# Hybrid convolution and attention layer on eight cores: query projection moved behind keys and values, attention filled with pointwise and partial output products

## What was changed

All 32 query tiles are computed directly behind keys and values, normed, and stored to a DRAM scratch `q_s`, from which a pair's queries are loaded beside its keys. The pointwise projection leaves its place before attention. Attention now has a fixed fill in every iteration, four matmuls in the first 64 iterations and three in the other 128: first the 32 pointwise tiles, then 48 of the 64 output tiles with the convolution half only (8 of the 16 matmuls), whose sums with the residual go to a DRAM scratch `part_s` in f32. As `hT` is not needed then, both branches' mixed tiles stay in SBUF (`mixa`, `mixb`). The output computes 16 whole tiles, and for the other 48 the attention half, adding the partial sums that are loaded through 20 buffers. The multiplication by the gate moves from VectorE to GpSimd for all but the last pair.

```diff
+    q_s = dt_s("q_s", [8, 128, 2048])
+    part_s = nc.dram_tensor("part_s", [48, 128, 512], F32, kind="Internal").ap()
...
+    def pe_qs(e):
+        for j in range(32):
+            hp, g = j // 4, j % 4
+            if g == 0:
+                e.wait_ge(*T.at(f"wk{hp}", 1))
+            e.wait_ge(*T.at("kTo", (7, j + 4) if j < 4 else ("q", j - 4)))
+            for c in range(16):
+                m = e.matmul(bank(KB[j % 4]), lhsT=wk[hp][:, c, :], rhs=hT[:, c, g * 512:g * 512 + 512], start=(c == 0), stop=(c == 15))
+            m.then_inc(*T.up("kproj", ("q", j)))
+            if j:
+                pe_qnorm(e, j - 1)
...
     def sp_keys(e, hp):
         e.dma_start(out=kT[hp % 2][:], in_=kT_s[hp].rearrange("p (g n) -> p g n", g=4)).then_inc(*T.dma(f"kT{hp % 2}", hp))
+        e.dma_start(out=qb[hp % 2][:], in_=q_s[hp].rearrange("p (g b n) -> p g b n", g=4, b=4)).then_inc(*T.dma(f"qb{hp % 2}", hp))
...
+    def part_at(n):
+        return 64 + (8 * n + 7) // 3 + 2
+
+    def sp_part(e, n):
+        if n == 0:
+            sp_parx(e, 0)
+            sp_parx(e, 1)
+        e.wait_ge(*T.at("pot", n))
+        if n + 2 < 48:
+            sp_parx(e, n + 2)
+        e.dma_start(out=pair(part_s[n]), in_=ot[n % 4]).then_inc(*T.dma(f"ost{n % 4}", ("p", n)))
...
+    def sp_parx(e, n):
+        e.dma_start(out=xr[n % 2][:], in_=rows(xres, n // 16, n % 16)).then_inc(*T.dma(f"xr{n % 2}", n))
...
+    def pe_fill(e, a, b):
+        for m in range(a, b):
+            n, c = m // 8, m % 8
+            if n < 32:
+                g, co = n // 8, n % 8
...
+                if c == 0:
+                    e.wait_ge(*T.at(*(("ya", n - 2) if n >= 2 else ("sum", n))))
+                x = e.matmul(bank(6 + n % 2), lhsT=pww[:, c, co * 128:co * 128 + 128], rhs=scm[c][:, g], start=(c == 0), stop=(c == 7))
...
+            else:
+                n -= 32
+                cb, tt = n // 16, n % 16
+                if c == 0:
+                    e.wait_ge(*T.at(*(("pot", n - 2) if n >= 2 else ("ya", 30 + n))))
...
+                x = e.matmul(bank(6 + n % 2), lhsT=sga[c][:, tt // 4, 128 * (tt % 4):128 * (tt % 4) + 128], rhs=woa[cb][:, c, :],
+                             start=(c == 0), stop=(c == 7))
...
+    def fill_end(it):
+        return 4 * it + 4 if it < 64 else 256 + 3 * (it - 63)
...
     def pe_attn(e):
         for it in range(NIT + 2):
             if it < NIT:
                 pe_scores(e, it)
-            if GAP[it]:
-                j, k = GAP[it]
-                pe_q(e, j, 8 * k, 8 * k + 8)
-            if it - 24 * 7 in OUT2:
-                pe_out2(e, OUT2.index(it - 24 * 7))
+                pe_fill(e, fill_end(it - 1) if it else 0, fill_end(it))
             if it >= 2:
                 pe_values(e, it - 2)
-            if it and GAP[it - 1] and GAP[it - 1][1]:
-                pe_qn(e, GAP[it - 1][0])
...
+    FT = [(3, tt) for tt in range(16)] + [(cb, tt) for cb in range(3) for tt in range(16)]
...
+        for n in range(6, 64):
+            cb, tt = FT[n]
...
+            if cb == 3:
+                part_a(n)
+                e.wait_ge(*T.at("mixc", tt // 4))
+            elif tt == 0:
+                e.wait_ge(*T.at(f"wo{WB[cb]}", (cb, 8)))
+            part_b(n, 0, 8)
...
+    def act_out(e):
+        e.wait_ge(*T.at("S", 191))
+        e.wait_ge(*T.at("mixc", 3))
...
+        for n in range(10, 64):
+            if n >= 20:
+                e.wait_ge(*T.at("ot", n - 20))
+            sp_xr(e, n)
```

More of the change, by code:

```diff
@@ L56 @@
 RING = [(n, c) for c in range(8) for n in ("glu", "val")] + [("bg", c) for c in range(8)] + \
-       [("gate", c) for c in range(8)] + [("q", c) for c in range(8)]
+       [("gate", c) for c in range(8)]
 RI = {x: n for n, x in enumerate(RING)}
@@ L171, in build_once @@
     LN_END = pos[0]
[L172 to L186, removed]
+    pos[0] = R1
+    mixa = sb("mixa", [128, 8, 2, 4, 512], BF16)
+    scm = [mixa[:, c, 0] for c in range(8)]
+    sga = [mixa[:, c, 1] for c in range(8)]
+    woa = [mixa[:, :, 0, i] for i in range(3)]
+    pos[0] = R1
+    otv = sb("otv", [128, 8, 2, 4, 256], F32)
+    ot = [otv[:, 2 * i:2 * i + 2, 0, 3] for i in range(4)]
@@ L187, in build_once @@
+    vp1, kT, qb, sg = [None] * 2, [None] * 2, [None] * 2, [None] * 2
+    pos[0] = LN_END
+    xrt = [sb(f"xrt{i}", [128, 512], F32) for i in range(10)]
+    pos[0] = LN_END
     kT[0] = sb("kT0", [128, 4, 1024], BF16)
     qb[0] = sb("qb0", [128, 4, 4, 128], BF16)
-    qb[1] = sb("qb1", [128, 4, 4, 128], BF16)
[L190 to L194, removed]
@@ L195, in build_once @@
-    pt = [sb(f"pt{i}", [128, 1024], BF16) for i in range(3)]
+    kp1 = sb("kp1", [128, 17, 4, 32], BF16)
+    vp1[0] = sb("vp1_0", [128, 17, 128], BF16)
+    assert pos[0] <= R1, pos[0] - R1
+    pos[0] = R2
+    mixb = sb("mixb", [128, 8, 2048], BF16)
+    assert pos[0] <= LN_END
+    MB = lambda hp: mixb[:, (hp + 4) % 8]
+    pos[0] = A0
+    tot = [[sb(f"tot{i}_{h}", [128, 512], F32) for h in range(2)] for i in range(3)]
+    xr = [sb(f"xr{i}", [128, 512], F32) for i in range(2)]
+    assert pos[0] <= R2, pos[0] - R2
@@ L196, in build_once @@
+    pos[0] = SB_BASE
+    xrh = [sb(f"xrh{i}", [128, 512], F32) for i in range(10)]
+    pos[0] = SB_BASE
+    kT[1] = sb("kT1", [128, 4, 1024], BF16)
+    qb[1] = sb("qb1", [128, 4, 4, 128], BF16)
+    vp1[1] = sb("vp1_1", [128, 17, 128], BF16)
+    vcl = [sb(f"vcl{i}", [128, 13, 128], BF16) for i in range(4)]
     sg[0] = sb("sg0", [128, 4, 512], BF16)
     sg[1] = sb("sg1", [128, 4, 512], BF16)
-    tot[0:2] = [[sb(f"tot{i}_{h}", [128, 512], F32) for h in range(2)] for i in range(2)]
-    mxo = [sb(f"mxo{g}", [128, 512], BF16) for g in range(4)]
@@ L200, in build_once @@
[L200 to L213, removed]
+    pt = [sb(f"pt{i}", [128, 1024], BF16) for i in range(3)]
@@ L215, in build_once @@
+    lnr = [sb(f"lnr{i}", [128, 512], F32) for i in range(2)]
+    acc = [sb(f"acc{i}", [128, 4, 4, 16, 8], F32) for i in range(2)]
+    assert pos[0] <= SB_BASE + 2 * 16 * HTW, pos[0]
+    xrf = xrt + xrh
     PP = [nc.alloc_psum_tensor(f"PP{i}", [128, 1024], F32) for i in range(4)]
@@ L250, in pool_program @@
         e.wait_ge(*T.at("hT", (7, 3)))
-        for n in range(4):
+        load_ring(0)
+        for hp in range(8):
+            e.wait_ge(*T.at("kproj", (7, hp)))
+            e.dma_start(out=wk[hp][:], in_=wsm[24 + hp]).then_inc(*T.dma(f"wk{hp}", 1))
+        for n in range(1, 4):
             load_ring(n)
@@ L265, in pool_program, with load_wo, pool_attn @@
         e.dma_start(out=pww[:], in_=pw_d).then_inc(*T.dma("pww", 0))
-        for n in range(RI["gate", 4], RI["q", 4]):
+        for n in range(RI["gate", 4], 32):
             load_ring(n)
+        pool_attn(e)
+    def load_wo(e, slot, key, rows):
+        e.dma_start(out=woa[slot], in_=wo_d[key][:, rows:rows + 8, :]).then_inc(*T.dma(f"wo{slot}", (key, rows)))
+    def pool_attn(e):
         for g in range(4):
@@ L270, in pool_program @@
         for hp in range(8):
-            if 1 <= hp < 5:
-                load_ring(RI["q", hp + 3])
+            if hp in (1, 2):
+                s = 2 * hp - 2
+                e.wait_ge(*T.at("pw", 8 * s + 7))
+                load_wo(e, s, s, 0)
             if hp:
                 gate_inverse(e, hp - 1, 2)
+                mix_b(e, hp - 1, 2)
                 gate_inverse(e, hp - 1, 3)
+                mix_b(e, hp - 1, 3)
             if hp < 7:
@@ L278, in pool_program, with mix_b @@
                     copy_keys(e, hp + 1, g)
-            if hp == 6:
[L280 to L283, removed]
+            if hp == 1:
+                e.wait_ge(*T.at("pw", 15))
+                load_wo(e, 1, 1, 0)
+            if hp == 4:
+                e.wait_ge(*T.at("part", 15))
+                load_wo(e, 0, 3, 0)
+            if hp == 6:
+                e.wait_ge(*T.at("part", 31))
+                load_wo(e, 1, 3, 8)
+            for g in range(2):
+                gate_inverse(e, hp, g)
+                if hp < 7:
+                    mix_b(e, hp, g)
         gate_inverse(e, 7, 2)
         gate_inverse(e, 7, 3)
[L286 to L294, removed]
+        e.wait_ge(*T.at("part", 47))
+        load_wo(e, 2, 0, 8)
+        for i in (1, 2):
+            e.wait_ge(*T.at("oproj", 15))
+            load_wo(e, 2 - i, i, 8)
+    def mix_b(e, hp, g):
+        if hp == 0 and g == 0:
+            e.wait_ge(*T.at("sgst0", 6))
+            e.wait_ge(*T.at("sgst1", 7))
+            e.wait_ge(*T.at("sws0", 6))
+            e.wait_ge(*T.at("sws1", 7))
+        if hp == 4 and g == 0:
+            e.wait_ge(*T.at("pw", 31))
+        e.wait_ge(*T.at("ginv", (hp, g)))
+        e.tensor_tensor(out=MB(hp)[:, 512 * g:512 * g + 512], in0=tot_of(hp, g)[0][:], in1=lnr[g % 2][:], op=ALU.mult
+                        ).then_inc(*T.up("mixb", (hp, g)))
     def taps(e, c):
@@ new lines, in pe_qnorm, with act_qs @@
+    def pe_qnorm(e, j):
+        e.wait_ge(*T.at("ksq", ("q", j)))
+        e.wait_ge(*T.at("kln", ("q", j - 1) if j else (7, 7)))
```

(171 more changed lines are left out.)

200 lines of the change are left out of this document (41 added, 159 removed).

## What the kernel has to compute

```python
D_MODEL = 2048; BATCH = 4; SEQ = 4096; CONV_KERNEL = 31; N_HEADS = 16; HEAD_DIM = 64
DILATED_PATTERNS = ((128, 1), (512, 4), (2048, 16))      # (window, dilation)

def hybrid_layer(x, ...):
    h = rms_norm(x, norm_g)
    a_val, a_glu, a_gate, q, k, v, b_gate = jnp.split(h @ w_in, SPLIT_POINTS, axis=-1)   # 1024 columns each
    u = causal_depthwise_conv(a_val * jax.nn.sigmoid(a_glu), conv_w, conv_b)
    u = jax.nn.silu(layer_norm(u, conv_norm_g, conv_norm_b)) @ conv_pw_w + conv_pw_b     # pointwise projection
    y_a = u * jax.nn.silu(a_gate)
    q = rms_norm(q per head, q_norm_g)
    k = rms_norm(k per head, k_norm_g)
    o = dilated_attention_mixture(q, k, v)   # three patterns, weighted by their softmax denominators
    y_b = o * jax.nn.silu(b_gate)
    return x + jnp.concatenate([y_a, y_b], axis=-1) @ w_out                              # 2048 x 2048
```

## The kernel as it stood

| what | value |
|---|---|
| time, median of 3 runs (range) | 1623.55 us (1622.02 to 1627.74) |
| the profiled execution: span of its slowest core | 1622.8 us |
| spans of the eight cores in it | 1606.9 to 1622.8 us |
| TensorE busy | 1543.7 us (95%) |
| VectorE, ScalarE, GpSimd busy | 625.9, 622.5, 280.1 us |
| TensorE's share of the chain that ended last | 88% |

### Its profile

One profiled execution on the slowest core, in us unless ns is written; L12 is line 12 of the kernel. 1 busy time (PEld: TensorE's weight loads), 2 busy tenths in 40 slices (PEclk: granted clock), 3 DMA queues, 4 the chain that ended last, 5 costly groups with the idle time before them and its releaser, 6 DMA issues.

```text
span 1622.8 us, 27923 instructions; the slowest of 8 cores (1606.9 to 1622.8 us)
## 1 busy us (share of the span) xinstructions
PE 1543.7 (95%) x10572; PEld 772.9 (48%) x10572; DVE 625.9 (39%) x859; ACT 622.5 (38%) x927; POOL 280.1 (17%) x180
## 2 busy tenths in 40 slices
PE   2999999999999999999999999989999997989999
PEld 0444444444445555555444444445555554434444
DVE  2413223413411343333450001467788877321211
ACT  2541542453331022212466312058888887300000
POOL 1012440341302322442000000002222221100000
PEclk8999999999999999999999999999999999989999
DMA  9782344134141343335267831155555448796554
GB/s 244 139 217 68 108 137 143 43 127 143 47 83 36 67 100 84 63 76 94 61 156 159 175 54 39 65 140 118 123 122 123 110 101 198 178 267 172 188 156 130
DMA packets 171393, 196.90 MB, mean 121 GB/s; under 512 B 112384, under 2 KB 132864, under 8 KB 165248
## 3 DMA queue, kind: packets, MB, share of 16 engines
q1 hardware_dynamic: 163344, 155.27, 33.2%
q0 software_dynamic: 7920, 39.85, 15.9%
HBM read 180.86 MB, written 54.07 MB: 145 GB/s over the span
## 4 chain that ended last, share of the span: by engine, by line
PE 88%; ACT 4%; DMA 3%; DVE 2%; issue 2%; SPq 0%; ACTq 0%; DVEq 0%
PE PP L604 14%; PE PP L638 14%; PE PP L445 14%; PE PP L425 14%; PE PP L1200 11%; PE PP L935 7%; PE PP L1041 4%; PE PP L686 3%; ACT pt L1113 3%; PE PP L1005 3%; DMA xr<-xres 2%; PE PP L618 1%; DMA xp<-xT 1%; DVE pt L1153 1%; PE PP L434 1%
## 5 line engine op out<-in xcount | busy, mean ns | idle before, releaser
L425 PE MATMUL PP<-hT,wk 128*128 128x512 bf16 x1024 | 235.5, 384 | 6.8 <-DVE hT L408 6.8
L604 PE MATMUL PP<-hT,ring 128*128 128x416 bf16 x1280 | 229.1, 339 | 0.0
L445 PE MATMUL PP<-wv,hT 128*128 128x512 bf16 x1024 | 223.5, 379 | 0.0
L638 PE MATMUL PP<-hT,ring 128*128 128x512 bf16 x1024 | 221.5, 379 | 0.0
L1113 ACT ACTIVATE pt<-PP 128x1024 bf16<-128x1024 f32 x192 | 188.1, 1019 | 80.6 <-PE PP L1005 80.2
L1200 PE MATMUL PP<-wo,mix 128*128 128x512 bf16 x928 | 202.8, 382 | 8.1 <-DVE ot L1210 8.1
L604 PEld LDWEIGHTS PP<-hT,ring 128*128 128x128 bf16 x1280 | 125.1, 98 | 100.9
L425 PEld LDWEIGHTS PP<-hT,wk 128*128 128x128 bf16 x1024 | 100.9, 99 | 132.7 <-issue 14.9
L445 PEld LDWEIGHTS PP<-wv,hT 128*128 128x128 bf16 x1024 | 100.1, 98 | 122.9 <-issue 3.4
L638 PEld LDWEIGHTS PP<-hT,ring 128*128 128x128 bf16 x1024 | 100.2, 98 | 120.8
L1153 DVE TENSOR_TENSOR pt<-pt,masks 128x1024 bf16<-128x1024 bf16 x192 | 138.7, 737 | 42.0 <-ACT pt L1113 41.3
(11 more groups left out here) (92 smaller groups left out, 1494.3 us busy)
## 6 DMA issues: line engine op xcount, KB each, us to landing
xp<-xT SPq DMA_DIRECT2D x28, 1024.0 KB, 12.9
ring<-wsm POOLq DMA_DIRECT2D x40, 512.0 KB, 8.1
xr<-xres SPq DMA_DIRECT2D x64, 256.0 KB, 3.5
out<-ot SPq DMA_DIRECT2D x64, 256.0 KB, 2.2
kT_s<-kTo SPq DMA_DIRECT2D x16, 512.0 KB, 2.9
v_s<-vst SPq DMA_DIRECT2D x32, 256.0 KB, 3.5
kT<-kT_s SPq DMA_DIRECT2D x8, 1024.0 KB, 9.4
vcl<-v_s SPq DMA_DIRECT2D x32, 256.0 KB, 4.5
```

The source lines that it names most:

```text
L425: m = e.matmul(bank(KB[hp % 4]), lhsT=wk[hp][:, c, :], rhs=hT[:, c, (k % 4) * 512:(k % 4) * 512 + 512], start=(c == 0), stop=(c == 15))
L445: m = e.matmul(bank(6 + cb), lhsT=hT[:, c, t0:t0 + 128], rhs=wv[cb][:, c, :], start=(c == 0), stop=(c == 15))
L604: m = e.matmul(bank(b + n % 2)[:, 0:CH], lhsT=w[:, ck, :], rhs=hT[:, ck, CH * k:CH * k + CH], start=(ck == 0), stop=(ck == 15))
L638: m = e.matmul(bank(g), lhsT=w[:, ck, :], rhs=hT[:, ck, g * 512:g * 512 + 512], start=(ck == 0), stop=(ck == 15))
```

## On the chip

The kernel now needs 0.62% more time.

The changed kernel takes 1.0062 times the time of the kernel before, with a 95% interval of 1.0044 to 1.0080: about 10 us more than 1623.55 us. The median of all seven runs is 1637.42 us.

The account below looks back on a forecast made before the run. The prediction took TensorE, with idle holes, to bound attention and output. Its terms, -9 -8 -3 +9 +12 +3 +3, summed to +7 us, halved for overlapping stalls: 1627 us, between 1602 and 1646.

Parts of the forecast that it names:

- TensorE bounds both stages, and the time follows its idle time: Attention and output: TensorE idle 37.2 of 335 us in attention, output busy 216.4 of 227; no multiplication added or removed.
- The wait of 8.8 us for the query norm goes: Attention: TensorE no longer waits 8.8 us for the query norm on ScalarE; -9 us in the sum.
- the evener fill saves 17 us of waits for exponentials and masks: Attention: evenly spread fill matmuls shorten TensorE's other waits within the 37.2 us idle, by an estimated 17 us.
- Each of 64 evacuations, hidden until now behind eight query matmuls, leaves 0.4 us open, 26 us: Attention: three or four fill matmuls plus scores cover only part of each 1.29 us accumulator bank evacuation; 26 us added.
- the sum had +9: Attention: 26 us of open evacuations against 17 us saved by evener fill, +9 us net.
- Residual tiles behind the keys, queries and value rows of the next pair cost +12 us: Attention's pair changes: small residual tiles of the partial output queue behind the pair's transfers, about 3 us at each of four.
- The output's late tile, -8: Output stage: most of one 8.1 us wait for a late residual tile goes, as 20 residual buffers are filled ahead.
- the clock, -3: Fewer waits and a clock nearer to 1, from 0.98, save another 3 us.
- denser traffic, +3: The denser output traffic costs 3 us.
- The passage to the convolution, +3: Between queries and convolution: the passage from one to the other costs 3 us.
- The sum of +7, halved, since stalls overlap: Whole kernel: all terms add to +7 us, of which half is taken because stalls overlap, giving 1627 us.

## Afterwards

### Why the slowdown was forecast, and why it came out larger

The forecast was 1627 us, slower with a chance of 0.43 against 0.37 for faster; the measured ratio to the kernel before is 1.0062 (1.0044 to 1.0080), about 10 us slower, or some 1634 us. The direction held, and the size, +3.5 us forecast, was a third of the measured one. That the direction held is in part luck, as the terms show: one of 11 us was missing, and two others were 9 us too large.

The main cause of the outcome: the fill of attention comes as three or four matmuls in each of 192 iterations, instead of eight in most of the places where an accumulator group opens. That leaves the evacuations of the two accumulator banks open, for 29.9 us where 6.6 were, and puts 106 more blocks of full-array matmuls between tiled products, about 11 us of busy time. With the same 640 matmuls in blocks of eight at the evacuations and a third buffer for residual tiles, the kernel took 0.9879 of the time before, while with the third buffer alone it took 1.0001; place and number of the blocks are worth 1.2% between these two. With the blocks of eight away from the evacuations it took 1678.13 us, so it is not their number alone. The second cause is late residual tiles: the third buffer alone took the kernel from 1.0062 to 1.0001.

Step by step:

- *TensorE bounds both stages, and the time follows its idle time.* Only in part. Idle time in attention, on the slowest core, was 36.2 us before and 34.7 after; what grew was busy time with no more work in it, by about 11 us.
- *The wait of 8.8 us for the query norm goes, and the evener fill saves 17 us of waits for exponentials and masks.* It held: the 8.8 us are gone, and the 10.2 and 6.6 us of the others became 1.0 in all.
- *Each of 64 evacuations, hidden until now behind eight query matmuls, leaves 0.4 us open, 26 us.* The size held: 63 waits with 29.9 us, of which 26.2 remain with three residual buffers. But not all were hidden before, as 6.6 us stood open in five waits near the end of attention. Against the 15.8 us saved on exponentials and masks that leaves +3.8 us where the sum had +9.
- *Missing from the sum: the number of blocks.* The forecast took a fill matmul as 0.22 us wherever it stands. A block costs about 0.1 us beside its matmuls, and 106 more of them, the 27 norm products of the kernel before counted as blocks, are about 11 us. With 112 blocks fewer and the same matmuls TensorE's busy time in attention was 13 us shorter, and with 192 more it was 18.5 us longer. This is the largest term that was not there. The Trainium skill's rule in TensorEngine Tiling (Array Packing), "Key Properties", that a change of mode drains TensorE, would have asked for it; the runs agree, with 0.10 to 0.12 us for each block.
- *Residual tiles behind the keys, queries and value rows of the next pair cost +12 us.* Right in mechanism, somewhat large: the third buffer gave back 8.4 us of attention on core 1, and 10 us of the kernel. The two traces by themselves would have said 2 us, because TensorE's waits are booked to VectorE's evacuations.
- *The output's late tile, -8, the clock, -3, denser traffic, +3.* The net of -8 came out as -7.3 us on the slowest core. It is no gain for the four cores of the kernel before that never had the wait, but these did not set the time.
- *The passage to the convolution, +3.* Measured 3.1 us.
- *The sum of +7, halved, since stalls overlap.* No row stood behind the halving, and no run tests it. In measured sizes the terms of the forecast are -8.8 for the query norm, -7.3 for the output, +3.8, +8.4 and +3.1: about -1 us, and so no slowdown. With the 11 us of the blocks they make +10, which is what was measured. What made the sum positive were two terms 9 us too large, evacuations net of evener fill and residual tiles, in place of the one that was missing.

The same comes out by stage, between the slowest cores of the two profiled executions and beyond the matmuls that moved: 6.6 us more ahead of attention (3.1 are the passage, 1.4 a longer wait in the first stage, and for 2 no cause was found), 9.5 more in attention, 7.3 less behind it, where the spans differ by 8.7 us.

The two gains do more than add. The blocks of eight at the evacuations alone gave 11 us, the third buffer alone 10, and both together 30. With the blocks but two buffers VectorE stood 20.1 us for the tiles instead of 9.6, the masks came late behind them, and the granted clock of the slowest core's attention was 0.95; with three buffers VectorE stood 3.4 us and the clock was 0.98. As both are held by VectorE's order of work, taking away one alone lets the other show.

### What to carry to other kernels

Fill matmuls are worth most where the engine would wait: the same 640 took about 1634 us of kernel time spread evenly, 1623.6 in blocks of eight at the evacuations, and 1678 in blocks of eight away from them. Find the place where a bank is evacuated, put a block there that is as long as the evacuation (1.29 us here, so six to eight matmuls), and count the blocks as well as the matmuls. A small transfer on the queue that also brings the next stage's operands needs buffers for that burst (about 10 us here), not for its median. And where an in-order engine waits for a transfer, the loss is booked elsewhere: look at that engine's own waits (9.6 us for tiles here) before taking the 2.0 us that the bounding engine shows.

### What the runs showed of the hardware that was not expected

- A block of full-array matmuls between products in 64-row and 64-column tiles costs about 0.1 us beside its matmuls, in blocks of three (0.10), of eight (0.11), and by the difference of busy time with the same matmuls in 112 blocks fewer (0.12) and 192 more (0.10).
- A wait of TensorE can cost more than its length. With the blocks of eight at the evacuations and two residual buffers, TensorE waited 3.7 us for a mask and then ran 5 us at a granted clock of 0.50 (1.2 of 2.4 GHz); in all, the slowest core was busy 333.5 us in attention where another, with a clock of 0.99, was busy 325.5 with the same matmuls.
- The mask of 128x1024 in bf16 takes 0.69 us on VectorE in the median, but up to 1.19 us in the kernel before and 1.76 in the kernel after. The change gave GpSimd a second multiplication for each group, and the mean rose from 0.74 to 0.81 us. One of the long ones in the kernel after, beside such a multiplication:

```profile
1315.08 1.27 POOL L322 TENSOR_TENSOR mixb<-tot,lnr 128x512 bf16<-128x512 f32 x1
...
1315.23 1.67 DVE L1185 TENSOR_TENSOR pt<-pt,masks 128x1024 bf16<-128x1024 bf16 x1
```

The Trainium skill, SBUF — State Buffer, "SBUF: two separate sides", describes a port pair that VectorE and GpSimd lock against one another for a whole instruction; these rows agree, as the mask ends 0.55 us after GpSimd does, which is the better part of its own 0.69 us. What it costs the kernel was not tried by a run of its own.
